# Triangular inverses of a chunked recurrence: two 64-row products side by side in the array, identity updates folded into the products

**Trace summary.** The page is one execution under the profiler, slowest core; times in us unless marked ns, Lnnn a source line. Parts: engine busy times, 40 slices in busy tenths (PEclk is TensorE's granted clock), DMA queues, the critical chain, the costliest instruction groups (busy, mean ns, idle before and its releaser), DMA issues.

```text
span 1071.9 us, 19802 instructions
## 1 busy us (share of the span) xinstructions
PE 1018.6 (95%) x8546; PEld 882.9 (82%) x8546; DVE 725.6 (68%) x1194; ACT 531.1 (50%) x804; POOL 35.2 (3%) x31
## 2 busy tenths in 40 slices
PE   5999989999999999999999999999899899999997
PEld 5788879986888887977687999998689769999995
DVE  6799868648989686645767677655777855544544
ACT  3358331335634694562546455444646655444552
POOL 0000044200000100000000000000000000000000
PEclk9999899999999999999999999999899999999998
DMA  9664353002486434633446767777536365455420
GB/s 384 256 257 168 139 227 128 7 5 80 157 314 211 180 160 147 255 149 135 159 177 265 281 240 276 306 290 303 238 98 256 118 236 213 180 179 213 158 79 40
DMA packets 15223, 205.42 MB, mean 192 GB/s; under 512 B 1816, under 2 KB 1816, under 8 KB 2976
## 3 DMA queue, kind: packets, MB, share of 16 engines
q1 hardware_dynamic: 14544, 202.55, 49.8%
q10 hardware_dynamic: 592, 1.61, 0.4%
HBM read 203.10 MB, written 1.05 MB: 190 GB/s over the span
## 4 chain that ended last, share of the span: by engine, by line
PE 84%; DVE 9%; ACT 3%; issue 2%; DMA 1%; SPq 0%; DVEq 0%; ACTq 0%
PE bank L452 20%; PE bank L454 20%; PE bank L453 20%; PE bank L753 6%; PE bank L401 4%; DVE slot_parts L1899 2%; PE bank L559 1%; PE bank L656 1%; DVE arena L2376 1%; ACT page_parts L1295 1%; DMA ring<-in_stream 1%; PE bank L734 1%; DVE arena L2364 1%; PE bank L629 1%; PE bank L1046 1%
## 5 line engine op out<-in xcount | busy, mean ns | idle before, releaser
L452 PE MATMUL bank<-page_parts 128*128 128x512 f32 (+2 forms) x1254 | 431.2, 344 | 6.6 <-DVE page_parts L2182 2.3
L1899 DVE TENSOR_TENSOR slot_parts<-ring,page_parts 128x2048 fp32r<-128x2048 f32 (+2 forms) x121 | 271.8, 2254 | 146.9 <-ACT page_parts L1295 146.3
L1295 ACT ACTIVATE page_parts<-ring 128x2048 fp32r<-128x2048 f32 (+2 forms) x121 | 226.8, 1885 | 146.4 <-PE bank L454 93.9
L453 PE MATMUL bank<-slot_parts,page_parts 128*128 128x512 f32 (+2 forms) x686 | 267.3, 390 | 0.0
L454 PE MATMUL bank<-page_parts 128*128 128x512 f32 (+2 forms) x686 | 267.3, 390 | 0.0
L452 PEld LDWEIGHTS bank<-page_parts 128*128 128x128 f32 x1254 | 239.6, 191 | 33.3 <-issue 5.6
L453 PE MATMUL bank<-page_parts 128*128 128x256 f32 x568 | 160.7, 283 | 0.0
L454 PE MATMUL bank<-page_parts,slot_parts 128*128 128x256 f32 x568 | 160.7, 283 | 0.0
L454 PEld LDWEIGHTS bank<-page_parts 128*128 128x128 f32 x686 | 130.4, 190 | 26.4
L453 PEld LDWEIGHTS bank<-slot_parts,page_parts 128*128 128x128 f32 x686 | 130.7, 190 | 24.6
L1352 ACT ACTIVATE arena<-bank 128x512 f32<-128x512 f32 (+2 forms) x134 | 74.1, 574 | 141.6 <-PE bank L454 73.0
(11 more groups left out here) (296 smaller groups left out, 1143.3 us busy)
## 6 DMA issues: line engine op xcount, KB each, us to landing
ring<-in_stream SPq DMA_DIRECT2D x95, 2048.0 KB, 8.6
arena<-in_x SPq DMA_DIRECT2D x2, 512.0 KB, 4.2
arena<-in_gn ACTq DMA_DIRECT2D x2, 512.0 KB, 14.0
out<-arena SPq DMA_DIRECT2D x2, 512.0 KB, 2.6
cc<-in_consts SPq DMA_DIRECT2D x1, 899.0 KB, 6.4
small<-in_cond ACTq DMA_DIRECT2D x1, 512.0 KB, 10.4
pc<-in_params SPq DMA_DIRECT2D x1, 287.5 KB, 6.6
arena<-in_head_sel ACTq DMA_DIRECT2D x1, 32.0 KB
```

The source lines that it names most:

```text
L452: mm(out, a[0], b[0], start=start, stop=False)
L453: mm(out, a[0], b[1], start=False, stop=False)
L1295: act(unit_parts(n)[0], unit_values(n)[1], ACT.Copy).then_inc(ac.step("w_hi"), 1)
L1899: tt(unit_parts(n)[1], lo, hi, ALU.subtract).then_inc(dv.step("w_lo"), 1)
```

**Starting point.**

| | before |
|---|---|
| median of 3 runs | 1073.94 us (1071.7 to 1078.06) |
| the profiled execution | 1073.71 us, span 1071.9 us |
| TensorE matmul busy | 1018.6 us, 95% of the span |
| VectorE busy | 725.6 us, 68% |
| ScalarE busy | 531.1 us, 50% |
| mean granted TensorE clock | 0.986 |
| chain that ended last, by engine | PE 84%, DVE 9%, ACT 3%, issue 2%, DMA 1% |
| of it, line 753 (`tiles64`) | 6% |

**Reference program.**

```python
    def step(S, inp):                       # RWKV-7, 16 heads of 64
        r_t, d_t, k_t, v_t, kk_t, b_t = inp
        sa = jnp.einsum('bhvk,bhk->bhv', S, kk_t)
        S = S * d_t[:, :, None, :] - sa[..., None] * b_t[:, :, None, :] + v_t[..., None] * k_t[:, :, None, :]
        y = jnp.einsum('bhvk,bhk->bhv', S, r_t)
        return S, y
...
    proj = h @ w_in                          # mLSTM
    q, k, v, ig, fg, og = jnp.split(proj, splits, axis=-1)
    i_pre = (ig + gate_b[0]).transpose(0, 2, 1)
    f_pre = (fg + gate_b[1]).transpose(0, 2, 1)
```

**Patch.** Products of two groups are now issued in turn, matmul by matmul (`side_by_side`). Group 0 stays on the two quadrants as before; groups 1, 2 and 3 send X and T to the other half of the output partitions, so that they use the two other quadrants. Their TT is held with its halves exchanged, which takes three more products (`TT0`) at the start, and the last level brings it back. VectorE turns X into I - X as it leaves PSUM, so that T (I - X) and (I - X)' TT are finished products, which ScalarE copies; VectorE subtracts nothing any more. The four `ada` quarters of levels 1 and 2 go behind the stage, into the first two steps of the chunk loop; the load of `ada` panel 5, and with it of the panels behind it, waits for the last X. The two mLSTM gates become one product of 40 columns (8 of them each gate's, at 0 and 32) in place of two of 8. Three `ada_direct` at layer boundaries pause before their sixth weight tile for a step of ScalarE's squares, and some panels change their order in the stream. The matmul with `head_sel` contracts 128 rows, 120 of them zeros, and no longer 8.

```diff
-            def ada_direct():
+            def ada_direct(pause=None):
...
                 for k in range(KT):
+                    if pause and k == 5:
+                        pe.wait_ge(*pause)
...
-            def tiles64(product, lhs, rhs):
+            CROSSED = (1, 2, 3)
+
+            def tiles(product, lhs, rhs, crossed):
+
                 b = claim(product)
+
+                def pair_at(j):
+                    for h in range(2):
+                        r, o = slice(h * LC, (h + 1) * LC), h ^ crossed
+                        ins = mm(b[o * LC:(o + 1) * LC, j * LC:(j + 1) * LC], lhs(r, j), rhs(r, j), start=True, stop=True)
+                    if j == 7:
+                        ins.then_inc(filled(product), 1)
+
+                return pair_at
+
+            def rows(buf, g):
+                return lambda r, j: buf[r, g, j, :]
+
+            def eye_rows(r, j):
+                return con("eye")[r, :]
+
+            def x_tiles(l, g):
+
+                pe.wait_ge(sem("ct"), 4 * (l - 1) + g + 1)
+                pe.wait_ge(*evacuated(("T", l - 1, g) if l > 1 else ("T0", g)))
+                return tiles(("X", l, g), rows(CT, g), rows(TI, g), g in CROSSED)
+
+            def t_tiles(l, g):
+
+                factor_ready(l, g)
+                return tiles(("T", l, g), rows(TTI, g), rows(XS, g), g in CROSSED)
+
+            def tt_tiles(l, g):
+
+                factor_ready(l, g)
+                return tiles(("TT", l, g), rows(XS, g), rows(TTI, g), l == 5 and g in CROSSED)
+
+            def factor_ready(l, g):
+
+                pe.wait_ge(*evacuated(("X", l, g)))
+                if l > 1:
+                    pe.wait_ge(*evacuated(("TT", l - 1, g)))
+                elif g in CROSSED:
+                    pe.wait_ge(*evacuated(("TT0", g)))
+
+            def side_by_side(straight, other=None):
+
                 for j in range(8):
...
+                    straight(j)
+                    if other:
+                        other(j)
 
             for g in range(4):
                 pe.wait_ge(sem("tt"), g + 1)
-                tiles64(("T0", g), rows(TTI, g), lambda q, j: con("eye")[q * LC:(q + 1) * LC, :])
+                t0 = tiles(("T0", g), rows(TTI, g), eye_rows, False)
+                side_by_side(t0, tiles(("TT0", g), eye_rows, rows(TTI, g), True) if g in CROSSED else None)
             for l in range(1, 6):
-                for g in range(4):
...
+                side_by_side(x_tiles(l, 0), x_tiles(l, 1))
+                for g in (2, 3):
                     if l == 1:
-                        pe.wait_ge(*evacuated(("T0", g)))
+                        side_by_side(x_tiles(l, g))
                     else:
...
+                        side_by_side(tt_tiles(l - 1, g), x_tiles(l, g))
+                if l < 5:
+                    side_by_side(t_tiles(l, 0), t_tiles(l, 1))
+                    side_by_side(tt_tiles(l, 0), t_tiles(l, 2))
+                    side_by_side(tt_tiles(l, 1), t_tiles(l, 3))
...
+            side_by_side(tt_tiles(5, 0), tt_tiles(5, 1))
+            pe.wait_ge(sem("v_centred"), 2)
+            side_by_side(pkv_tiles(0, 0), tt_tiles(5, 2))
+            side_by_side(pkv_tiles(0, 1), tt_tiles(5, 3))
+            side_by_side(pkv_tiles(1, 0))
+            side_by_side(pkv_tiles(1, 1))
...
-            for a in range(2):
-                for k in range(KT):
-                    ins = mm(b[0:8, a * T:(a + 1) * T], par("gate_w")[:, k * 16 + a * 8:k * 16 + a * 8 + 8], hT2[:, k, :],
-                             start=(k == 0), stop=(k == KT - 1))
+            for k in range(KT):
+                at = k // 4 * 64 + k % 4 * 8
+                ins = mm(b[0:40, 0:T], par("gate_w")[:, at:at + 40], hT2[:, k, :], start=(k == 0), stop=(k == KT - 1))
...
             ada_direct()
+            split_panel(("up", 0, 0), (3, 4, 14))
+            ada_direct((sem("x_sq"), 7))
+            mlp(0)
+
+
             ada_direct()
-            mlp(0)
-
-
-            ada_direct()
-            ada_direct()
+            stage[0] = "mla"
+            q_a = split_spans("q_a", (0, 1536, 4, 15), (1536, 3072, 4, 16))
+            ada_direct((sem("x_sq"), 9))
...
             split_panel(("up", 1, 0), (3, 4, 14))
-            ada_direct()
+            ada_direct((sem("x_sq"), 11))
             mlp(1)
...
+                if name == ("ada", 5):
+                    sp.wait_ge(*finished(("X", 5, 3)))
                 sp.dma_start(ring[:, i % SLOTS, :], stream[i]).then_inc(sem(f"slot_loaded{i % SLOTS}"), 16)
...
             for l in range(1, 6):
-                for g in range(4):
-                    copy(XS[:, g].rearrange("p j t -> p (j t)"), ("X", l, g))
...
+                if l > 1:
+                    tt_copy(l - 1, 2)
+                    tt_copy(l - 1, 3)
+                if l < 5:
+                    t_copy(l, 0)
+                    t_copy(l, 1)
+                    t_copy(l, 2)
+                    tt_copy(l, 0)
+                    t_copy(l, 3)
+                    tt_copy(l, 1)
...
             for l in range(1, 6):
                 for g in range(4):
-                    for name, dst in (("T", TI), ("TT", TTI)):
-                        if (l, name) == (5, "T"):
-                            continue
-                        dve.wait_ge(*finished((name, l, g)))
-                        tt(dst[:, g], dst[:, g], bank((name, l, g))[:, :].rearrange("p (j t) -> p j t", j=8),
-                                      ALU.subtract).then_inc(dv.frees((name, l, g)), 1)
-                    if l < 3 and g % 2:
-                        ada(1)
+                    dve.wait_ge(*finished(("X", l, g)))
+                    if l > 1:
+                        dve.wait_ge(*finished(("TT", l - 1, g)))
+                    tt(XS[:, g], eye, bank(("X", l, g))[:, :].rearrange("p (j t) -> p j t", j=8), ALU.subtract).then_inc(
+                        dv.frees(("X", l, g)), 1)
                 beside(l)
...
             for c in range(NC_ - 1):
                 if c < 2:
+                    ada(2)
                     gate_rows(c)
```

More of the change, by code:

```diff
@@ L64 @@
                         ("kv_norm2", 8), ("kv_latent", 2), ("q_latent", 3), ("head_g", 8),
-                        ("gate_w", 128), ("gate_b", 2), ("k_norm", HD), ("q_norm", HD))
+                        ("gate_w", 128), ("gate_b", 1), ("k_norm", HD), ("q_norm", HD))
 def constants():
@@ L275, in build @@
         PT2 = cols(14, 768, 1536).rearrange("p (a n) -> p a n", a=2)
-        head_sel = gn[0:8, 0, :]
+        head_sel = gn[:, 0, :]
         DIAGF = gn[:, 1, :]
@@ L747, in _ @@
             turn("bt", lambda j: bhat[:, j, :])
-            def tiles64(product, lhs, rhs):
+            CROSSED = (1, 2, 3)
+            def tiles(product, lhs, rhs, crossed):
                 b = claim(product)
-                for j in range(8):
[L752 to L757, removed]
+                def pair_at(j):
[5 more added lines that the diff above has]
+                return pair_at
@@ L759, in _ @@
             for g in range(4):
                 pe.wait_ge(sem("tt"), g + 1)
-                tiles64(("T0", g), rows(TTI, g), lambda q, j: con("eye")[q * LC:(q + 1) * LC, :])
+                t0 = tiles(("T0", g), rows(TTI, g), eye_rows, False)
+                side_by_side(t0, tiles(("TT0", g), eye_rows, rows(TTI, g), True) if g in CROSSED else None)
             for l in range(1, 6):
-                for g in range(4):
-                    pe.wait_ge(sem("ct"), 4 * (l - 1) + g + 1)
+                side_by_side(x_tiles(l, 0), x_tiles(l, 1))
@@ new lines, in pkv_tiles @@
+            def pkv_tiles(tb, hp):
+                return tiles(("pkv", tb, hp), lambda r, j: PK[r, tb, hp, j, 0, :],
+                             lambda r, j: Vr[r, tb, (2 * j + hp) * HD:(2 * j + hp + 1) * HD], False)
+            side_by_side(tt_tiles(5, 0), tt_tiles(5, 1))
[4 more added lines that the diff above has]
+            side_by_side(pkv_tiles(1, 1))
@@ L1095, in _ @@
                     b = claim(("m", h))
-                    mm(b[:, 0:T], head_sel[:, h * P:(h + 1) * P], m_row[0:8, :], start=True, stop=True).then_inc(filled(("m", h)), 1)
+                    mm(b[:, 0:T], head_sel[:, h * P:(h + 1) * P], m_row, start=True, stop=True).then_inc(filled(("m", h)), 1)
                     b = claim(("qk", h))
@@ L1129, in _ @@
             ada_turned()
-            stage[0] = "mla"
-            q_a = split_spans("q_a", (0, 1536, 4, 15), (1536, 3072, 4, 16))
             unit_of["cq"] = q_a
@@ L1266, in _ @@
             zero_for_the_other(Q1T_OF)
+            pool.wait_ge(sem("zeros"), 2)
+            pool.wait_ge(sem("y_gated"), 4)
+            nc.gpsimd.memset(head_sel, 0.0).then_inc(sem("sel_zero"), 1)
+            pool.wait_ge(sem("sel_zero"), 1)
             pool.wait_ge(*finished(("wo_b", 1, 1)))
             zero_for_the_other(Q2T_OF)
+            pool.wait_ge(sem("zeros"), 4)
+            nc.gpsimd.memset(m_row, 0.0).then_inc(sem("m_zero"), 1)
+            pool.wait_ge(sem("m_zero"), 1)
```

(39 more changed lines are left out.)

**Effect.** New time over old: 0.9912, so faster.

| | before | after |
|---|---|---|
| median, 6 runs each | 1073.96 us | 1063.76 us |
| lowest to highest | 1071.6 to 1078.06 us | 1061.7 to 1068.62 us |
| ratio after to before, 95% interval | | 0.9912 (0.9884 to 0.994) |
| the profiled execution | 1073.71 us, span 1071.9 us | 1068.62 us, span 1066.8 us |
| TensorE matmul busy | 1018.6 us | 995.1 us |

The change made the kernel faster by 10 us, 0.9%. The forecast was 28 us: 1046 us, in a range of 1038 to 1066 us. The measured time lies in that range, near its slow end, with a third of the forecast gain; a gain this small, under 2%, is the outcome "same" of the forecast, which had a chance of 0.07. The profiled execution after is the slowest of its six, with a mean granted clock of 0.984 where the others have 0.987 to 0.990, so the medians are compared for totals and the traces for places.

What follows compares the result with a forecast made beforehand. TensorE was taken to bound the inverse stage, with four quadrants adding pace and the other engines binding nearly as hard. Gains of 24.5 us there and 3.5 us in the gates sum to 28 us: 1046 us, range 1038 to 1066 us.

Steps and rivals of the forecast that it cites:

- forecast at 44 us: Inverse stage: 6.5 us a level, 32.5 in all, plus 4 start, 3 VectorE's ada, 5 tail.
- the 24.5 us that hung on it: Inverse stage: gain forecast from shortening it from 68.7 to 44 us.
- 36 passes of 0.95 us: Inverse stage: 67 products, three of them added, go in 36 passes, 31 of them pairs: 34 us.
- The rival: Inverse stage: issue already limits line 753, pairs take twice 0.95 us; about 1078 us; slower had chance 0.05.
- an unchanged pace without waits: Inverse stage: four quadrants add no pace but the waits go; kernel about 1065 us.
- had at zero: Layer boundaries, held load and moved ada, in VectorE's waiting time: counted as no gain or cost.
- The waits of the old stage: Inverse stage before: 60.5 of 68.7 us are products, some 8 us waits and a slower first part.
- The forecast's balance: Inverse stage, each level: GpSimd's masks 5.8 us, VectorE's evacuations 2.7 us plus side work; 6.5 us estimated.

Runs made afterwards that it cites:

- the added blocks: Changed kernel plus three blocks of 384 independent matmuls each (two quadrants, four, four with 128 columns) ahead of the inverses: 1131.02 us in one run.

**Why the kernel gained 10 us and not 28.**

The main cause: in the inverse stage TensorE's instructions arrive too slowly for four quadrants, so that the stage, forecast at 44 us, took 70 us and gained nothing. They come in packets of 16,384 bytes, each good for some 127 matmul records, and a burst with its packet takes 3.9 us, about 31 ns a record. Before, the array itself took 29.5 ns a record on two quadrants, so the stage ran almost exactly at the pace of its instructions without showing it. The change made the array faster and left the number of instructions nearly the same (96 records more, 2144 for 2048 with the value products): 2144 at 30.7 ns (3.93 us for 128) are 65.8 us. One pause of 4.3 us, some 2.7 longer than the others, and the last burst at half clock account for most of what is left to the 70 us that the stage takes, against 68.7 us before. The 10 us that the kernel did gain come from the mLSTM gates with `head_sel` and from the layer boundaries: without the new stage the change measured 1062.16 us, with it 1063.76.

- **The step that failed** is "I take it that records of 64 columns can also be issued twice as fast", with the 24.5 us that hung on it: 36 passes of 0.95 us, most of them pairs of products, in a stage of 44 us. Over the stage the records came at 30.7 ns each, no faster than the 29.5 of before. The prediction said that no row showed its assumption. Its evidence, Gram products on four quadrants with 128 columns at 30.5 ns a record, was right about the array, but one number cannot tell an array limit from a limit on records: both kinds of product took about 30 ns a record though one had twice the columns of the other, and that is also how a limit on records looks. The packet count of the page before (68 instruction packets, 1.11 MB) was at hand as well.
- **The rival was right, and the number was luck.** The forecast named the opposite case, that issue already limits the products, with some 1078 us. That mechanism is the one that held; for the new stage alone it sums to about 1082 us without the gates, and 1076.25 us was measured. That 1063.76 us lies in the forecast's range, and close to the 1065 us that it gave for an unchanged pace without waits, owes nothing to either sum: the pauses grew from 5.6 to 27.7 us, and some 6 to 8 us came from what the forecast had at zero or did not see (the boundaries, 3.5 to 5.5 us, and the mLSTM loop, 2.7).
- **The waits of the old stage** (some 8 us by the forecast, with a slower first part) were packets of instructions as well: each of its four pauses ended 1.3 to 1.5 us after a packet had landed that came while weight panels were loading.
- **What the array does** was forecast well: a block of independent four-quadrant matmuls did 128 records in 2.09 us, 16.3 ns each and not 29.4. The same block then paused 1.4 to 1.9 us until the next packet had come, though it waited for no engine, and averaged 27 ns over its 20.7 us.
- **Waits between the engines are not the pauses.** With half of the levels' matmuls left out and every wait kept, the stage lasted 46 us and not 70: 24 us less, where 25 were expected if instructions set the pace and 12 to 15 if waits between the engines made the pauses. The forecast's balance, in which GpSimd and VectorE bind nearly as hard as TensorE, was never reached; GpSimd came onto the chain only in that run (5.2 us).
- **The new stage alone cost 4 us** (1076.25 us, ratio 1.0034, 1.001 to 1.0059), and the rest of the change without it took 1062.16 us, as little as the whole change. In the trace of the stage alone the stage itself is 1.1 us longer than before, and the loss, 5.4 us by the end of the chunk loop, follows it: with a pause of 3.7 us at the stage's end, where the held weight panels began to load, TensorE's granted clock fell to half, 1.2 GHz, for 13.7 us, and the chunk loop ran at that. The profiled execution of the whole change shows the same 13.7 us. The parts do not add up exactly: beside the other parts the stage's price is not clear of noise (ratio to before 0.9912, 0.9884 to 0.994, with it and 0.9899, 0.9869 to 0.9928, without it).
- **The gates** were sized right: 7.1 us became 3.6 us (3.5 forecast). But the same part holds some 2.7 us more that the prediction did not count: the loop of the eight mLSTM heads took 38.5 us and not 41.2. With `head_sel` contracting 128 rows, two groups of matmuls in that loop take 4.8 us each and not 5.6, and the weight loads' waits between 8-row and 128-row matmuls (2.7 and 2.5 us before) are gone. The gates and `head_sel` alone gave 4 to 5 us (1066.49 us for 1071.71 us before on the same chip, ratio 0.9962, 0.994 to 0.9984).
- **The boundaries** were counted as zero and gave nearly as much: with them alone the kernel took 1066.24 us for 1071.71 us before, ratio 0.9967 (0.9941 to 0.9992). In the traces nearly all of it lies at the last layer's boundary. The norm there ends 3 us earlier: the next weights are loaded ahead of an `ada` panel, so that VectorE has split them sooner and the norm no longer stands behind that split. And TensorE's idle time ahead of the transposes shrank from 4.75 to 0.64 us; behind the longer one the clock had stood at half for 10.2 us, so that 16 transposes took 3.67 us and not 1.97.
- **The `ada` quarters** moved into the chunk loop cost nothing that the trace shows: VectorE waits 18.2 us for TensorE there in one stretch. What holding the load does by itself was not tried; it kept the stage free of other traffic, and the stage's longest pause, with the half clock, stands where the held panels begin to load.

The Trainium skill, on the page "Runtime: NRT & Kernel Launch", section "Instruction fetch mechanics", says that instructions are refilled in blocks of 16 KiB, 256 instructions, and that the cost of crossing a block is "mostly hidden". The packets of this trace agree with the block (16,384 bytes, some 254 records); hidden it is not here: the stage's pauses add up to 27.7 us.

The Trainium skill, on the page "TensorEngine Tiling (Array Packing)", section "Performance Considerations", promises more speed from packing and counts about 60 cycles of overhead for each matmul, by an estimate from that figure 25 ns at 2.4 GHz, which would leave little to gain at 64 columns. Bursts at 16.3 ns a record in this trace differ from it, and the measurement decides: that overhead is not what takes the gain back.

**What to carry to other kernels.**

Before small matmuls are spread over more of the array, count records, not columns: where rows of different shapes all take about 30 ns a record, look at the instruction packets beside them, and ask whether a change lowers the number of instructions. Idle time put down to "issue", in even pauses, with one instruction packet to each, was instruction supply here; a block of the same instructions that waits for nothing told it from waits between engines. Look, too, at what loads beside such a stage: its instruction packets were 5.0 to 7.1 us apart only where weight panels were loading. And a wait of a few microseconds on TensorE can cost more behind it than in it: at the last layer's boundary half clock for 10.2 us stood behind a wait of 4.75 us, and none behind 0.64 us, when work that is there anyway had been moved into the gap.

**What the runs showed of the hardware that was not expected.**

- TensorE's instructions came in packets of 16,384 bytes, one at a time, 3.4 to 4.6 us apart when it could use them faster, with no other DMA traffic, 3.9 us on average in the changed kernel: about 31 ns a matmul record with its weight load there, 27 ns in the block of independent matmuls. A packet started only 1.3 to 1.6 us into the burst of the one before.
- While weight panels were loading at some 400 GB/s, packets came up to 7.1 us apart. One pause was longer than the others, 3.7 to 4.8 us, at the same place near the end of the stage in all four kernels with the new stage; its packet came 6.1 to 7.1 us after the one before, just after the held panels had begun to load. That the loads delay the packets fits all eight traces and was not tried by itself.
- Near that pause the clock fell to half for 13.7 us in two of the four traces, for 6.8 us in the one with the added blocks and for 3.4 us in the one with half of the matmuls; what decides between them was not tried.
- A matmul that contracts 8 rows among matmuls of 128 rows cost about 0.3 us of weight-load wait at each change of shape (2.7 us in 8 and 2.5 us in 7 waits); the 120 rows of zeros that replace it cost no time that the trace shows.
